# Turning the residual input with two transposing transfers in place of 64 TensorE transposes

## The diff under test

The 64 transposes and the 16 copies from `psX` into `xT` are gone. Instead ScalarE, during the input projection, loads x once more, 128 tokens at a time, into one buffer (`x_whole`), takes the two 16-bit words of each float apart with two copies (`part_x`) into one buffer (`x_half`), and stores these to a DRAM scratch of 2048 rows x 1024 words, in which the rows of low and high words alternate. After the attention the sync engine's queue reads the scratch back with two transposing transfers of two-byte words, 2 MB each, straight into `xT`: token and word alternate along a row of `xT`, which makes floats again. The loads and stores of ScalarE are issued from its own queue; the transposing transfers stand in the sync engine's queue among the loads of weights and gates. The loads of x for the old turns are gone.

```diff
-            def load_x(t, peeled, slot):
-                if not peeled:
-                    sp.wait_ge(xr_t, t - 1)
-                dst = xr_pre[slot][:] if peeled else xr[:, slot]
-                sp.dma_start(dst, x[0, bass.ds(P * t, P), :]).then_inc(xr_in[slot], 16)
+            def turn_x(side):
+
+                sp.dma_start_transpose(xT[:, HK * side:HK * (side + 1), :].bitcast(u16),
+                                       x_rows[:, HK * side * P:HK * (side + 1) * P]).then_inc(xT_in, 16)
...
             load_ab(N3 + 2, N3 % 2, 2)
-            load_x(2, False, 0)
+            sp.wait_ge(yo_lo, 4)
+            turn_x(0)
             load_ab(N3 + 3, (N3 + 1) % 2, 3)
             load_gates(1, False)
+            turn_x(1)
             with sp.Fori(1, KT // 2 - 1) as j:
                 for u in range(2):
-                    load_x(2 * j + u + 1, False, (u + 1) % 2)
                     load_ab(N3 + u + 2 + 2 * j, (N3 + u) % 2, 2 * j + u + 2)
                     load_gates(2 * j + u, False)
...
+            def load_whole(t):
+
+                act.dma_start(x_whole[:], x[0, t * P:(t + 1) * P, :]).then_inc(x_again, 16)
+
+            def part_x(t, half):
+
+                if half == 0:
+                    act.wait_ge(x_again, 16 * (t + 1))
+                    if t:
+                        act.wait_ge(x_stored, 16 * t)
+                pairs = x_whole[:].bitcast(u16).rearrange("p (d s) -> p d s", s=2)
+                nc.scalar.activation(x_half[:, half], pairs[:, :, half], ACT.Copy).then_inc(x_split, 1)
+                if half == 1:
+                    act.wait_ge(x_split, 2 * t + 2)
+                    act.dma_start(x_rows[2 * t * P:2 * (t + 1) * P].rearrange("(p s) d -> p s d", s=2), x_half[:]).then_inc(x_stored, 16)
+                    if t + 1 < TT:
+                        load_whole(t + 1)
+
+            load_whole(0)
             take(0)
+            part_x(0, 0)
+            part_x(0, 1)
             split_hi(2, 0, raw_need(2), used=3)
             take(1)
+            part_x(1, 0)
+            part_x(1, 1)
             split_hi(3, 1, raw_need(3))
...
+            part_x(2, 0)
+            part_x(2, 1)
             take(2)
...
             take(3)
+            part_x(3, 0)
+            part_x(3, 1)
             block_hi(2)
             block_hi(3)
             for q in range(len(DUOS)):
...
                         copy_duo(q, i)
                     if g + RING < N_PROD * len(DUOS):
                         block_hi(g + RING)
+                    if g < TT:
+                        part_x(TT // 2 + g // 2, g % 2)
...
-            def mixed(m, u):
-
-                act.wait_ge(xr_t, m + 1)
-                nc.scalar.activation(xT[:, 0:4, bass.ds(P * m, P)],
-                                     psX[:, 2 * u].rearrange("p (k t) -> p k t", k=4), ACT.Copy).then_inc(xT_a, 1)
...
-            def keep_x(m, u):
-
-                dve.wait_ge(xr_t, m + 1)
-                nc.vector.tensor_copy(xT[:, 4:8, bass.ds(P * m, P)],
-                                      psX[:, 2 * u + 1].rearrange("p (k t) -> p k t", k=4)).then_inc(xT_v, 1)
...
-            dve.wait_ge(xT_a, TT)
-            dve.wait_ge(xT_v, TT)
+            dve.wait_ge(xT_in, 32)
...
-            def turn_residual(src, t_slot):
-
-                for k in range(KT):
-                    last = nc.tensor.transpose(psX[:, 2 * t_slot + k // 4, (k % 4) * P:(k % 4 + 1) * P], src[:, k * P:(k + 1) * P], ident[:])
-                last.then_inc(xr_t, 1)
...
-            pe.wait_ge(xr_in[0], 16)
-            turn_residual(xr_pre[0], 0)
-            pe.wait_ge(xr_in[1], 16)
-            pe.wait_ge(o_ready, NIT)
-            pe.wait_ge(z_ready, 4 * KT)
-            turn_residual(xr_pre[1], 1)
```

More of the change, by code:

```diff
@@ L20, in hybrid_trunk @@
     f32r = mybir.dt.float32r
+    u16 = mybir.dt.uint16
     ALU = mybir.AluOpType
@@ L223, in hybrid_trunk @@
         tB = place("tB", [P, PAD + S])
+        cursor[0] = STAGE + size_of([P, 2, S])
+        x_whole = place("x_whole", [P, D])
+        x_half = place("x_half", [P, 2, D], u16)
         cursor[0] = GATE_STAGE
@@ L235, in hybrid_trunk @@
         TAIL = cursor[0]
-        xr = place("xr", [P, 2, D])
+        cursor[0] += size_of([P, 2, D])
         mg = place("mg", [P, 2, 2, HALF])
@@ L251, in hybrid_trunk @@
         assert OLO <= MASKS <= OLO + size_of([P, D])
-        xr_pre = [at("xr_pre0", [P, D], MASKS), at("xr_pre1", [P, D], RAW)]
         oraw.append(at("oraw1", [P, 2, S], OLO + size_of([P, 2, S])))
@@ L340, in hybrid_trunk @@
         resid = nc.dram_tensor("residual_scratch", [D, S], f32).ap()
+        x_rows = nc.dram_tensor("x_halves_scratch", [2 * S, D], u16).ap()
         x_in = [sem(f"x_in{t}") for t in range(TT)]
@@ L376, in hybrid_trunk @@
         ab_read, c_sum = sem("ab_read"), sem("c_sum")
-        xr_in = [sem("xr_in0"), sem("xr_in1")]
-        xr_t, xT_a, xT_v, c_hi, c_lo = sem("xr_t"), sem("xT_a"), sem("xT_v"), sem("c_hi"), sem("c_lo")
+        x_again, x_split, x_stored, xT_in = sem("x_again"), sem("x_split"), sem("x_stored"), sem("xT_in")
+        c_hi, c_lo = sem("c_hi"), sem("c_lo")
         res = [sem("res0"), sem("res1")]
@@ L739, in _ @@
                 if q == 1:
+                    sp.wait_ge(x_stored, 16 * TT)
                     load_shifted(ldA, U_KC, kc_in)
@@ L795, in _ @@
                     load_o(0, 0, S, o_in[0])
-                    load_x(0, True, 0)
-                    sp.wait_ge(t_done, first_block[NIT - 1])
-                    load_x(1, True, 1)
                 if it >= 1:
@@ L825, in _ @@
             load_ab(N3 + 2, N3 % 2, 2)
-            load_x(2, False, 0)
+            sp.wait_ge(yo_lo, 4)
+            turn_x(0)
             load_ab(N3 + 3, (N3 + 1) % 2, 3)
             load_gates(1, False)
+            turn_x(1)
             with sp.Fori(1, KT // 2 - 1) as j:
                 for u in range(2):
-                    load_x(2 * j + u + 1, False, (u + 1) % 2)
                     load_ab(N3 + u + 2 + 2 * j, (N3 + u) % 2, 2 * j + u + 2)
                     load_gates(2 * j + u, False)
-            load_x(KT - 1, False, (KT - 1) % 2)
             load_parts(N4, N4 % 2, w_out_u[:, 0:4, 0:P], w_out_u[:, 4:8, 0:P])
@@ L1291, in _, with mixed @@
                 part_hi(ohi[:, 2:4, h * HALF:(h + 1) * HALF], oraw[1][:, :, h * HALF:(h + 1) * HALF])
-            act.wait_ge(yo_lo, 6)
-            def mixed(m, u):
-                act.wait_ge(xr_t, m + 1)
-                nc.scalar.activation(xT[:, 0:4, bass.ds(P * m, P)],
-                                     psX[:, 2 * u].rearrange("p (k t) -> p k t", k=4), ACT.Copy).then_inc(xT_a, 1)
+            def mixed(m):
                 for h in range(2):
@@ L1302, in mixed @@
                                          scale=0.5).then_inc(c_hi, 1)
-            mixed(0, 0)
+            mixed(0)
             split_hi(N3 + 2, N3 % 2, raw_need(N3 + 2))
-            mixed(1, 1)
+            mixed(1)
             with act.Fori(1, KT // 2) as j:
@@ L1310, in _ @@
                     split_hi(n + 1 + 2 * j, (n + 1) % 2, 32 * j + raw_need(n + 1))
-                    mixed(2 * j + u, u)
+                    mixed(2 * j + u)
             def item_hi(g):
@@ L1936, in _ @@
             part_lo(ylo[:, :, HALF:], yraw[:, :, HALF:], yhi[:, :, HALF:], 4)
-            dve.wait_ge(xr_t, 2)
             part_lo(olo[:, 0:2], oraw[0][:], ohi[:, 0:2], 5)
-            def keep_x(m, u):
-                dve.wait_ge(xr_t, m + 1)
-                nc.vector.tensor_copy(xT[:, 4:8, bass.ds(P * m, P)],
-                                      psX[:, 2 * u + 1].rearrange("p (k t) -> p k t", k=4)).then_inc(xT_v, 1)
             split_lo(N3 + 1, (N3 + 1) % 2)
             dve.wait_ge(yo_lo, 4)
-            for m in range(2):
-                keep_x(m, m)
             for h in range(2):
@@ L1979, in _ @@
                     split_lo(n + 1 + 2 * j, (n + 1) % 2)
-                    keep_x(2 * j + u, u)
                     mix(n + 2 * j, 2 * j + u, u)
-            dve.wait_ge(xT_a, TT)
-            dve.wait_ge(xT_v, TT)
+            dve.wait_ge(xT_in, 32)
             def item_lo(g):
@@ L2640, in _, with mixers @@
             pe.wait_ge(m_win, GR * NIT)
-            def turn_residual(src, t_slot):
-                for k in range(KT):
-                    last = nc.tensor.transpose(psX[:, 2 * t_slot + k // 4, (k % 4) * P:(k % 4 + 1) * P], src[:, k * P:(k + 1) * P], ident[:])
-                last.then_inc(xr_t, 1)
[L2648 to L2654, removed]
+            def mixers(n, slot, m, peeled):
                 pe.wait_ge(w_lo, n + 1)
@@ L2678, in mixers @@
                         attention_part(h)
-            pe.wait_ge(xr_in[0], 16)
-            turn_residual(xr_pre[0], 0)
-            pe.wait_ge(xr_in[1], 16)
-            pe.wait_ge(o_ready, NIT)
-            pe.wait_ge(z_ready, 4 * KT)
-            turn_residual(xr_pre[1], 1)
             for m in range(2):
-                mixers(N3 + m, (N3 + m) % 2, m, m, m)
+                mixers(N3 + m, (N3 + m) % 2, m, m)
```

(2 more changed lines are left out.)

## The program it belongs to

```python
h = rmsnorm(x, norm1_g)
proj = h @ w_in                      # queries, keys, values, gates, pool input, merge gates
a = nsa_attention(q, ...) @ w_attn_proj
b = pool_mixer(u_pool, ...) @ w_pool_proj
x = x + (merge[..., 0, :] * a + merge[..., 1, :] * b) @ w_out     # the residual x is added here
h = rmsnorm(x, norm2_g)
x = x + square(relu(h @ w_ff1)) @ w_ff2
return rmsnorm(x, final_g)
```

## Where the time went without the edit

| what | value |
|---|---|
| time, median of 3 runs | 1385.67 us (1385.59 to 1386.15) |
| span of the profiled execution (no other time is recorded for it) | 1385.2 us |
| TensorE (PE) busy | 1374.7 us, 99% of the span, granted clock 9 of 9 in every slice |
| VectorE (DVE) busy | 1039.6 us, 75% |
| ScalarE (ACT) busy | 739.7 us, 53% |
| GpSimd (POOL) busy | 207.9 us, 15% |
| chain that ended last | PE 96%, DVE 1%, ACT 1%, DMA 1%, issue 1% |
| mean DMA rate | 110 GB/s |

### One profiled run, no edit

One profiled execution on the slowest core, in us unless ns is written; L12 is line 12 of the kernel. 1 busy time (PEld: TensorE's weight loads), 2 busy tenths in 40 slices (PEclk: granted clock), 3 DMA queues, 4 the chain that ended last, 5 costly groups with the idle time before them and its releaser, 6 DMA issues.

```text
span 1385.2 us, 19117 instructions
## 1 busy us (share of the span) xinstructions
PE 1374.7 (99%) x6581; PEld 1138.1 (82%) x6581; DVE 1039.6 (75%) x2050; ACT 739.7 (53%) x1437; POOL 207.9 (15%) x203
## 2 busy tenths in 40 slices
PE   9999999999999999999999999999999999999998
PEld 7788778888888888788888888888888888888887
DVE  6977487888788878856568877778695968777764
ACT  6433446666666666522235655545454645555464
POOL 5233100101010100000230030212213040302100
PEclk9999999999999999999999999999999999999999
DMA  7446531222222121754232184654738192846553
GB/s 223 123 152 178 160 91 54 65 62 65 60 68 61 48 68 47 236 182 151 76 94 89 47 146 97 129 107 85 136 82 162 49 157 69 150 94 122 106 168 122
DMA packets 162141, 151.75 MB, mean 110 GB/s; under 512 B 12691, under 2 KB 125127, under 8 KB 162048
## 3 DMA queue, kind: packets, MB, share of 16 engines
q1 hardware_dynamic: 145920, 121.20, 28.9%
q0 software_dynamic: 16128, 29.37, 14.4%
HBM read 94.43 MB, written 56.10 MB: 109 GB/s over the span
## 4 chain that ended last, share of the span: by engine, by line
PE 96%; DVE 1%; ACT 1%; DMA 1%; issue 1%; POOL 0%; ACTq 0%; POOLq 0%; DVEq 0%
PE psU L2282 5%; PE psU L2283 5%; PE psU L2284 5%; PE psX L2552 5%; PE psU L2735 4%; PE psU L2737 4%; PE psU L2736 4%; PE psX L2282 4%; PE psX L2283 4%; PE psX L2284 4%; PE psU L2772 4%; PE psU L2774 4%; PE psU L2773 4%; PE psX L2735 3%; PE psX L2737 3%; PE psX L2736 3%
## 5 line engine op out<-in xcount | busy, mean ns | idle before, releaser
L1038 POOL DMA_DIRECT2D residual_scratch<-csum x112 | 98.3, 915 | 483.0 <-DVE csum L2166 415.7
L1989 DVE TENSOR_TENSOR ring_lo<-raw,ring_hi 128x512 fp32r<-128x512 f32 x150 | 103.0, 686 | 62.6 <-ACT ring_hi L1334 62.4
L1334 ACT ACTIVATE ring_hi<-raw 128x512 fp32r<-128x512 f32 x150 | 92.6, 624 | 64.0 <-PE psU L2774 23.3
L1221 ACT ACTIVATE pth<-psX 128x512 fp32r<-128x512 f32 x148 | 88.1, 595 | 71.8 <-PE psX L2552 71.1
L1887 DVE TENSOR_TENSOR ptl<-psX,pth 128x512 fp32r<-128x512 f32 x132 | 90.4, 688 | 25.5 <-ACT pth L1221 23.9
L1213 ACT ACTIVATE prob<-prob,nb 128x640 f32<-128x640 f32 (+7 forms) x128 | 93.4, 730 | 25.3 <-DVE nb L1861 25.2
L2282 PE MATMUL psX<-ahi,whi 128*128 128x512 f32 x256 | 103.3, 403 | 0.1
L2283 PE MATMUL psX<-alo,whi 128*128 128x512 f32 x256 | 100.9, 394 | 0.0
L2284 PE MATMUL psX<-ahi,wlo 128*128 128x512 f32 x256 | 100.5, 393 | 0.0
L2552 PE MATMUL psX<-ident,prob 128*128 128x128 f32 x592 | 89.5, 273 | 0.3 <-DVE ptl L1887 0.2
L1010 POOL TENSOR_TENSOR wlo<-wraw,whi 128x1024 fp32r<-128x1024 f32 x14 | 33.6, 2402 | 329.6 <-DVE prob L1875 329.6
(11 more groups left out here) (377 smaller groups left out, 4043.5 us busy)
## 6 DMA issues: line engine op xcount, KB each, us to landing
raw<-in_w_ff_dram SPq DMA_DIRECT2D x120, 256.0 KB, 4.3
residual_scratch<-csum POOLq DMA_DIRECT2D x112, 256.0 KB, 5.9
wraw<-in_w_in_dram SPq DMA_DIRECT2D x21, 512.0 KB, 4.1
gate_scratch<-zst SPq DMA_DIRECT2D x32, 256.0 KB, 3.8
mg<-gate_scratch SPq DMA_DIRECT2D x16, 512.0 KB, 3.4
proj_scratch<-stage SPq DMA_DIRECT2D x30, 256.0 KB, 2.0
duo_w<-in_w_in_dram SPq DMA_DIRECT2D x20, 256.0 KB, 4.6
xt<-in_x_dram SPq DMA_DIRECT2D x8, 512.0 KB, 7.9
```

The lines of the kernel that those rows point to most:

```text
L1038: pool.dma_start(resid[rows, cols], sums[b][e][:], accum_op=ALU.add).then_inc(added[b][e], 16)
L1334: nc.scalar.activation(weights_of(g)[0], raw_of(g), ACT.Copy).then_inc(w_hi, 1)
L1989: nc.vector.tensor_tensor(lo, raw_of(g), hi.bitcast(f32), ALU.subtract).then_inc(w_lo, 1)
```

## Measured

Slower: a run takes 0.77% more time than it did.

| | before | after |
|---|---|---|
| time, median | 1386.15 us (1385.59 to 1387.6, 5 runs) | 1397.17 us (1394.68 to 1398.35, 5 runs) |
| ratio | | 1.0077, 95% interval 1.0065 to 1.0090 |

The account below looks back on a forecast made before the run. TensorE, busy 99% of the span, was taken to bound the kernel: 7 us off for the transposes, 4 to 8 us back for ScalarE's waits, the transposing transfers roughly hidden, giving 1385.0 us, range 1379 to 1399 us.

Parts of the forecast that it names:

- 64 transposes are worth 7 us of TensorE: Mixer stage: TensorE bounds the kernel there, so the 64 removed transposes, 0.11 us each, count in full: 7 us off.
- The 0.92 us wait for VectorE's low parts: First mixer step: TensorE's 0.92 us wait for olo shrinks, because VectorE loses two copies there.
- One buffer makes every second copy wait for a load and a store: First duos: each such wait is 4 to 5 us, ScalarE's evacuations come late, TensorE waits; costs 4 to 8 us.
- three cycles of 7.5 to 8.5 us: Duos: two products that take 5.4 us stretch to 7.5 to 8.5 us, three times, putting ScalarE behind.
- The slack of a step, about 11 us: Mixer steps: this slack hides roughly a 2 MB transposing transfer of perhaps 8 to 12 us, gates and weights queued behind.
- the worst case: Transposing transfers: each 2 MB takes four times a 512 KB load's time, 14 to 19 us at worst.
- The strongest way to the other side: Mixer stage: transposing transfers take 20 us or more each, gate tiles come late twice, time about 1400 us.

Follow-up runs that it names:

- half tiles: The changed kernel with x loaded, split and stored in half tiles of 512 channels, two buffers each, against the kernel before: 1393.07 us, ratio 1.0049.

## Review

### Why the prediction was wrong

The prediction was 1385.0 us and no real change; the time was 1397.17 us against 1386.15. Its sum had three terms: 7 us off for the 64 transposes, 4 to 8 us on for ScalarE's waits while it takes x apart, and nothing for the two transposing transfers, which the slack of a mixer step was to hide. The first term was nearly right, the second too small, and the third, put at nothing, measured 7.0 us.

**Main cause.** ScalarE stood in front of its own loads. Half of the copies of x into words were packed behind the first eight products of the duos (the paired units of the input projection), with a single buffer, so that every second copy waited up to 4.6 us for a tile whose load had been issued only behind the copies before it; the evacuations behind it in ScalarE's order came late, and TensorE waited for those. With only the places of these copies spread, everything else as in the change, the kernel took 1388.39 instead of 1397.17 us, 8.8 us less, although the loads landed no sooner. With the preparation alone added to the kernel before, transposes kept, it took 1394.39 us, 8.5 us more.

**The second cause** was the sync engine's queue. With the two transposing transfers cut into eight the kernel took 1390.18 us, 7.0 us less. With both mended it took 1382.44 us, 0.9976 of before. The two causes together are thus 14.7 us, more than the 11 us by which the kernel became slower, because the transposes that are gone give part of it back.

Point by point:

- *64 transposes are worth 7 us of TensorE.* The price, 0.11 us each, read from 16 in 1.76 us, was about right: with the transfers cut into pieces the stretch of the kernel that had the transposes came out 6.5 us shorter than before. The 0.92 us wait for VectorE's low parts at the first mixer step, which was to shrink, stayed at 1.0 us in two waits. Of the 6.5 us, 3.5 were left in the time with both causes mended. The rest went in the duo stage, where the weights landed after a median of 7.0 us instead of 3.7; the sum had no term for this, and that the added traffic delayed them is not shown by a run of its own.
- *One buffer makes every second copy wait for a load and a store, and this costs 4 to 8 us.* The mechanism was right: it is the one that the trace shows, with TensorE idle for 6.6 us in the duo stage. The cycle was right as well: 7.5 to 8.5 us for two products were foreseen, and the first copies of the four tiles started 9.3, 8.5 and 7.5 us apart. The term was mis-sized: 8.8 us by the run with the copies spread, 10.6 us in the profile. By the prediction's own figures three cycles of 7.5 to 8.5 us in place of 5.4 are 6.3 to 9.3 us, and it took 4 to 8 without a row for the reduction. It also counted idle time alone: behind two waits, of 3.4 and 2.8 us, the granted clock was 0.54 and 0.50 for 3.6 and 3.1 us, which is 3.2 us more.
- *The slack of a step, about 11 us, hides a transposing transfer of 8 to 12 us.* This is the step that failed. The sum treated the transfer as data, behind which other data lands a little later. But the instruction held the issuing queue for 11.9 and 11.2 us, so that the gate tiles were issued only then; VectorE had stood idle for 6.9 and 6.7 us when they landed, and TensorE waited 2.4 and 0.9 us and ran 3.6 us at a granted clock of 0.55. With 512 KB pieces, which held the queue about 3 us, the waits for these tiles were gone, and with them 7.0 us. The length was set too low as well: four times a 512 KB transfer's 3.4 us, which the prediction called the worst case, is the 13.6 us that was measured, and the 8 to 12 us put in its place came from no row.
- *The strongest way to the other side: transfers of 20 us or more, gates late twice, about 1400 us.* The gates did come late twice, but at 13.6 us from issue to landing and not 20. The late gates alone cost 7.0 us, and the time came near 1400 us only because the preparation cost more than assumed. That the range, 1379 to 1399 us, held the time is in part luck of this kind.

The Trainium skill, Advanced Engine Details and Errata, section X-Bar Transpose (TRN2), says that "TRN2 transpose DMAs are as fast as regular DMAs". The trace agrees in the rate: 2 MB took a median of 13.6 us from issue to landing, which is 154 GB/s, the rate of a single 512 KB gate tile before (3.4 us). What the kernel paid for was another thing, the queue held for 11 to 12 us.

The Trainium skill, TensorE: Matmul & The Clock Gate, Part 1, says that the clock gate passes part of the pulses by how busy TensorE was recently. The trace after agrees: 0.85 us busy in 4.2 us, and then a granted clock of 0.54. A wait of this length did not always have that effect: with half tiles a wait of 3.1 us, and with the transfers in pieces one of 3.3 us, were followed by a granted clock of 1.00.

What stays open: the preparation alone is 8.5 us above before, so the other half of the change adds another 2.8 us in the medians, while in the two profiles, which are one execution each, the stretch with the mixers came out 1 us shorter than before. The changed kernel's runs are 3.7 us apart, and this was not resolved further.

### What to carry to other kernels

A load that an in-order compute engine waits for has to be issued a full landing time ahead of its use, counted in the engine's own work between the two; if there is one buffer, the places of use have to lie that far apart. Where TensorE is busy 99% of the time, a wait can cost more than its length, since what the clock loses afterwards has to be added: here half as much again. A large transposing transfer in a queue is to be priced by how long its issue holds the queue, not only by its bytes: cut it into pieces that fit between the loads that are needed on time.

### What the runs showed of the hardware

- A transposing transfer of two-byte words held the sync engine's queue 11.2 and 11.9 us for 2 MB after the change, and 2.8 to 5.2 us for 512 KB. The plain loads of 256 KB of the mixers' two weights, in the same queue, took a median of 0.4 and 0.5 us to issue and 0.85 us at most.
- After the change the granted clock fell to half behind waits of 3.4, 2.8 and 2.4 us and stayed there 3.1 to 3.6 us; behind the waits of 0.3 to 0.9 us in the same stages of that profile it did not. The length of the wait alone does not decide it: over all profiles 9 of the 11 waits of over 2 us were followed by such a fall, those of 3.1 and 3.3 us above were not, and with the copies spread and the transfers in pieces a wait of 0.8 us was followed by 0.72 over 6 us.
- An issue on ScalarE's queue is not free for ScalarE: a store and a load of 128 rows of 4 KB kept it 0.95 to 0.97 us from its next instruction, and with half the bytes in shorter rows 1.33 us.
